# A two-direction WKV scan: value products summed in the output's accumulator, another form of the state step, the output copy on another engine

### What does this kernel compute?

```python
def wkv7_scan(r, w, k, v, kk, a, reverse):
    def step(state, inp):
        r_t, w_t, k_t, v_t, kk_t, a_t = inp
        sa = jnp.einsum('bhvk,bhk->bhv', state, -kk_t)
        state = (state * w_t[:, :, None, :] + sa[..., None] * (kk_t * a_t)[:, :, None, :]
                 + v_t[..., None] * k_t[:, :, None, :])
        return state, jnp.einsum('bhvk,bhk->bhv', state, r_t)
    xs = tuple(jnp.moveaxis(t, 1, 0) for t in (r, w, k, v, kk, a))
    _, ys = lax.scan(step, jnp.zeros((B, H, N, N), jnp.float32), xs, reverse=reverse)
    return jnp.moveaxis(ys, 0, 1)
```

### What does the change do?

`mask_v` no longer writes `G`; it writes the accumulator `Q` of the output, split by which half of the rows reads and which half of the accumulator is written, and `from_state` then adds to it. The tile `mv` and its copies are gone, `add_p` is a plain copy, and the output's copy is done by ScalarE (`keep_y`). The state step is an addition of `S` and `s0`, followed by a product with the decay. `mask_v` of chunk 1 and `cross_product` stand at other places in TensorE's order, and `whole_inverse` stands at the head of VectorE's turn.

```diff
--- before.py
+++ after.py
@@ -812,10 +812,9 @@
         xt_over = s.sb("wkv_xt_over", [P, H, BLK])
         half_inv = s.sb("wkv_half_inverse", [P, 2 * H, BLK])
         inv = s.sb("wkv_inverse", [P, 2 * H, CH])
-        mv = s.sb("wkv_mv", [P, 2, 2, H * CH])
         pp = s.sb("wkv_p", [P, H, CH])
         s0 = s.sb("wkv_state_decayed", [P, 2, RF, CH])
-        s1 = s.sb("wkv_state_decayed_twice", [P, 2, RF, CH])
+        s1 = s.sb("wkv_state_sum", [P, 2, RF, CH])
         y = s.sb("wkv_y_tile", [P, 2, H * CH])
         Q = s.ps("ps_wkv_q", [P, 2, 2, RF * CH])
         W = s.ps("ps_wkv_w", [P, H, CH])
@@ -824,9 +823,9 @@
         LV = s.ps("ps_wkv_levels", [P, 2, 2, H, BLK])
         G = s.ps("ps_wkv_g", [P, 2, 512])
         names = ("consts_in", "v_turned", "v_kept", "bk_turned", "bk_kept", "products", "lbm_ready", "nt_ready",
-                 "mv_full", "mv_kept", "lev_ready", "x_ready", "xt_ready", "xt_over", "x1_part", "xt_first",
+                 "lev_ready", "x_ready", "xt_ready", "xt_over", "x1_part", "xt_first",
                  "z_full", "z_kept", "xz_full", "half_full", "half_kept", "cross_full", "inv_parts", "inv_ready",
-                 "start_full", "p_ready", "u_full", "u_kept", "s_full", "y_full", "y_kept", "s1_ready", "s0_ready")
+                 "start_full", "p_ready", "u_full", "u_kept", "s_full", "y_full", "y_kept", "s_summed", "s0_ready", "mv_crossed")
         m = {n: s.sem("wkv_" + n) for n in names}
         ar_loaded = [s.sem(f"wkv_ar_loaded{b}") for b in range(AR)]
         bk_loaded = [s.sem(f"wkv_bk_loaded{b}") for b in range(BK)]
@@ -865,10 +864,10 @@
 
             return slice(2 * CH * c, 2 * CH * c + 2 * CH)
 
-        def decay(i, k, d, f):
+        def decay(i, k, d):
 
             n, to = where(i + k, d), 1 - chunk(k, d)
-            return consts["p_end"][:, d, f, 2 * n + to:2 * n + to + 1]
+            return consts["p_end"][:, d, :, 2 * n + to].unsqueeze(2).to_broadcast([P, RF, CH])
 
         heads = [(g, f) for f in range(RF) for g in range(2)]
         RUN_ENDS = (RUNS[0][1], RUNS[1][1])
@@ -951,7 +950,7 @@
             def turn_v(i):
                 pe.wait_ge(v_loaded, 64 * i + 64)
                 if i >= 1:
-                    pe.wait_ge(m["mv_kept"], 4 * i)
+                    pe.wait_ge(m["bk_kept"], 2 * i)
                 else:
                     pe.wait_ge(m["lbm_ready"], 4)
                 for d in range(2):
@@ -971,24 +970,28 @@
                         mm = nc.tensor.transpose(G[:, c, P * f:P * f + P], bk[:, i % BK, d, f, pair(c)], ident)
                 mm.then_inc(m["bk_turned"], 1)
 
-            def mask_v(i, k):
-
-                if k == 0:
-                    pe.wait_ge(m["bk_kept"], 2 * i + 2)
+            def mask_v(i, k, own_side):
+
+                if not own_side:
                     pe.wait_ge(m["v_kept"], 2 * i + 2)
+                    pe.wait_ge(m["y_kept"], 2 * i + k)
                 else:
-                    pe.wait_ge(m["mv_kept"], 4 * i + 2)
-                for g, f in heads:
+                    pe.wait_ge(m["mv_crossed"], 2 * i + k + 1)
+                for f in range(RF):
                     for d in range(2):
                         c = chunk(k, d)
                         r = 1 - c
-                        mm = nc.tensor.matmul(G[:, r, CH * hh(g, f):CH * hh(g, f) + CH], lbm[half(r), i % LB, 2 * d + c, slot(c, g, f)],
-                                              uv[half(r), i % 2, c, d, 2 * f + g], start=True, stop=True)
-                mm.then_inc(m["mv_full"], 1)
+                        g = r if own_side else 1 - r
+                        mm = nc.tensor.matmul(Q[:, g, d, CH * f:CH * f + CH], lbm[half(r), i % LB, 2 * d + c, slot(c, g, f)],
+                                              uv[half(r), i % 2, c, d, 2 * f + g], start=(not own_side and f == 0), stop=True, skip_group_check=True)
+                if not own_side:
+                    mm.then_inc(m["mv_crossed"], 1)
 
             def level_z(i, l):
                 pe.wait_ge(m["lev_ready"], LEVELS * i + l + 1)
                 pe.wait_ge(m["x_ready"], LEVELS * i + l)
+                if l == 1 and i >= 1:
+                    pe.wait_ge(m["half_kept"], i)
                 for d, f, c, b in level_tiles:
                     h = H * d + RF * b + f
                     mm = nc.tensor.matmul(LV[half(b), c, 0, RF * d + f], lev[half(c), l, h], x[half(c), i % 2, h], start=True, stop=True)
@@ -996,8 +999,6 @@
 
             def level_xz(i, l):
                 pe.wait_ge(m["z_kept"], 4 * i + l)
-                if l == 1 and i >= 1:
-                    pe.wait_ge(m["inv_ready"], i)
                 pe.wait_ge(m["xt_over"], 4 * i + l)
                 for d, f, c, b in level_tiles:
                     right = xt[half(c), i % 2, H * d + RF * b + f] if b == c else xt_over[half(b), RF * d + f]
@@ -1028,12 +1029,11 @@
             def from_state(i, k):
 
                 pe.wait_ge(m["s0_ready"], 2 * i + k + 1)
-                pe.wait_ge(m["y_kept"], 2 * i + k)
-                for n, (f, d) in enumerate((f, d) for f in range(RF) for d in range(2)):
+                for f, d in ((f, d) for f in range(RF) for d in range(2)):
                     c = chunk(k, d)
                     for g in range(2):
                         mm = nc.tensor.matmul(Q[:, g, d, CH * f:CH * f + CH], ar[half(g), i % AR, d, f, pair(c)], s0[half(g), c, f],
-                                              start=(n == 0), stop=True, skip_group_check=True)
+                                              start=False, stop=True, skip_group_check=True)
                 mm.then_inc(m["start_full"], 1)
 
             def from_values(i, k):
@@ -1087,9 +1087,9 @@
                 if inner:
                     idle(j, 24)
                     level_z(j + 1, 1)
-                    dense(j)
                     idle(j, 3)
                 if seq:
+                    cross_product(j)
                     from_state(j, 0)
                     fill(j, 3)
                 if inner:
@@ -1114,9 +1114,12 @@
                     level_xz(j + 1, 2)
                     dense(j)
                     idle(j, 3)
+                if seq:
+                    mask_v(j, 1, False)
                 if ahead:
                     products(j + 2, 0, 1)
                 if seq:
+                    mask_v(j, 1, True)
                     from_state(j, 1)
                     fill(j, 3)
                 if ahead:
@@ -1147,12 +1150,10 @@
                     level_xz(j + 1, 4)
                     dense(j)
                     idle(j, 3)
-                    mask_v(j + 1, 0)
+                    mask_v(j + 1, 0, False)
                     half_product(j + 1)
-                    dense(j)
+                    mask_v(j + 1, 0, True)
                     idle(j, 3)
-                    mask_v(j + 1, 1)
-                    cross_product(j + 1)
             fill(N - 1, 10)
 
         @block.scalar
@@ -1195,15 +1196,14 @@
                     ins = nc.scalar.mul(uv[half(c), i % 2, c, d], W[half(c)], -1.0)
                 ins.then_inc(m["u_kept"], 1)
 
-            def decay_again(i, k):
-                if k == 1 and i + 1 in RUN_ENDS:
-                    return
-                act.wait_ge(m["s0_ready"], 2 * i + k + 1)
+            def keep_y(i, k):
+                act.wait_ge(m["y_full"], 2 * i + k + 1)
+                if i >= 1:
+                    act.wait_ge(y_stored[k], 32 * i)
                 for d in range(2):
-                    c = chunk(k, d)
-                    for f in range(RF):
-                        ins = nc.scalar.mul(s1[:, 1 - c, f], s0[:, c, f], decay(i, k, d, f))
-                ins.then_inc(m["s1_ready"], 1)
+                    c = 1 - chunk(k, d)
+                    ins = nc.scalar.copy(y[half(c), k].rearrange("p (f g t) -> p g f t", f=RF, g=2), Q[half(c), :, d].rearrange("p g (f t) -> p g f t", f=RF))
+                ins.then_inc(m["y_kept"], 1)
 
             def keep_nt(i):
                 act.wait_ge(m["lbm_ready"], 4 * i + 4)
@@ -1215,12 +1215,6 @@
                                          lbm[half(c), i % LB].rearrange("p (d c) h t -> p d c h t", d=2)[:, :, c, :, CH * c:CH * c + CH])
                 ins.then_inc(m["nt_ready"], 1)
 
-            def keep_mv(i, k):
-                act.wait_ge(m["mv_full"], 2 * i + k + 1)
-                if i >= 1:
-                    act.wait_ge(m["y_kept"], 2 * (i - 1) + k + 1)
-                nc.scalar.copy(mv[:, k, 0], G[:, 0]).then_inc(m["mv_kept"], 1)
-
             def keep_half(i):
                 act.wait_ge(m["half_full"], i + 1)
                 nc.scalar.copy(half_inv[:].rearrange("p (d h) t -> p d h t", d=2), LV[:, :, 1]).then_inc(m["half_kept"], 1)
@@ -1231,14 +1225,13 @@
                     copy_over(j + 1, 1)
                     keep_z(j + 1, 1)
                 if seq:
-                    decay_again(j, 0)
                     keep_u(j, 0)
                 if inner:
                     copy_over(j + 1, 2)
```

(43 more changed lines are left out.)

### What does the profiler show before the change?

The page is one execution under the profiler, slowest core; times in us unless marked ns, Lnnn a source line. Parts: engine busy times, 40 slices in busy tenths (PEclk is TensorE's granted clock), DMA queues, the critical chain, the costliest instruction groups (busy, mean ns, idle before and its releaser), DMA issues. The chain is left out here.

```text
span 2595.5 us, 53626 instructions
## 1 busy us (share of the span) xinstructions
PE 2379.0 (92%) x22387; PEld 1896.0 (73%) x22387; DVE 1674.4 (65%) x2471; ACT 1105.1 (43%) x1933; POOL 793.6 (31%) x511
## 2 busy tenths in 40 slices
PE   4999999999997999999889799998999996999997
PEld 2778777788886888888878666666877884566664
DVE  4744468976563565656477566666886876666664
ACT  3310033344431565656455455553123221666664
POOL 2222245454442444544123200002200000545553
PEclk7999999999998998999999999999999997999998
DMA  7234434444434233322143611104756445999994
GB/s 302 100 134 138 139 109 150 146 143 143 147 123 168 60 101 88 89 77 77 49 144 101 164 34 32 30 12 158 240 159 225 167 146 222 340 347 327 329 309 102
DMA packets 196193, 394.07 MB, mean 152 GB/s; under 512 B 39856, under 2 KB 105168, under 8 KB 182896
## 3 DMA queue, kind: packets, MB, share of 16 engines
q1 hardware_dynamic: 173776, 322.58, 37.1%
q0 software_dynamic: 12960, 36.59, 5.1%
q10 hardware_dynamic: 9216, 31.46, 3.0%
HBM read 294.57 MB, written 106.48 MB: 155 GB/s over the span
## 5 line engine op out<-in xcount | busy, mean ns | idle before, releaser
L99 PE MATMUL ps_in<-h_t_low,w_in_high 128*128 128x512 f32 x960 | 381.3, 397 | 0.0
L100 PE MATMUL ps_in<-h_t_high,w_in_low 128*128 128x512 f32 x960 | 374.2, 390 | 0.0
L101 PE MATMUL ps_in<-h_t_high,w_in_high 128*128 128x512 f32 x960 | 373.9, 390 | 0.0
L99 PEld LDWEIGHTS ps_in<-h_t_low,w_in_high 128*128 128x128 f32 x960 | 180.4, 188 | 47.6 <-issue 9.3
L1269 POOL TENSOR_TENSOR wkv_levels<-wkv_nt,level_mask 128x1024 f32<-128x1024 f32 x60 | 140.7, 2364 | 231.9 <-ACT wkv_nt L1214 231.9
L101 PEld LDWEIGHTS ps_in<-h_t_high,w_in_high 128*128 128x128 f32 x960 | 180.2, 188 | 38.3
L100 PEld LDWEIGHTS ps_in<-h_t_high,w_in_low 128*128 128x128 f32 x960 | 180.4, 188 | 34.8
L508 ACT COPY p_row<-ps_in 128x512 f32<-128x512 f32 x72 | 42.1, 589 | 288.3 <-PE ps_in L101 244.5
L330 POOL CAST w_in_high<-w_in_tile 128x1024 fp32r<-128x1024 f32 x40 | 47.9, 1198 | 340.4 <-PE ps_in L101 339.1
L3106 PE MATMUL ps_xy<-w_tile,hidden_turned 128*128 128x512 f32 x272 | 125.1, 603 | 12.1 <-DMA w_tile<-in_w 10.8
L2243 POOL TENSOR_TENSOR fin_y<-fin_y 128x1024 f32<-128x1024 f32 x6 | 15.6, 2600 | 363.6 <-DMA fin_y<-wkv_y 363.6
(11 more groups left out here) (432 smaller groups left out, 6288.9 us busy)
## 6 DMA issues: line engine op xcount, KB each, us to landing
merged_t<-in_w SPq DMA_DIRECT2D x36, 1024.0 KB, 11.4
w_tile<-in_w SPq DMA_DIRECT2D x34, 1024.0 KB, 14.6
w_now<-in_w SPq DMA_DIRECT2D x30, 1024.0 KB, 13.9
wkv_in<-front_area SPq DMA_DIRECT2D x24, 1024.0 KB, 5.0
w_in_tile<-in_w_in SPq DMA_DIRECT2D x40, 512.0 KB, 3.6
front_area<-in_w_ada SPq DMA_DIRECT2D x8, 2048.0 KB, 9.5
p_t<-p_mixed ACTq DMA_DIRECT2D x24, 512.0 KB, 3.3
gates<-p_mixed ACTq DMA_DIRECT2D x16, 768.0 KB, 4.0
```

The lines of the kernel that those rows point to most:

```text
L99: nc.tensor.matmul(out, w[0], x[1], start=start, stop=False)
L100: nc.tensor.matmul(out, w[1], x[0], start=False, stop=False)
L101: return nc.tensor.matmul(out, w[0], x[0], start=False, stop=stop)
```

### How fast was the old version?

| what | value |
|---|---|
| time, median of three executions | 2588.1 us |
| profiled execution: its span | 2595.5 us |
| profiled execution: mean granted TensorE clock | 0.963 |
| TensorE / VectorE / ScalarE / GpSimd busy, whole span | 92% / 65% / 43% / 31% |
| scan: start of the first and of the last of the 12 pairs of inverse sums (L1332) | 873.9 and 1267.2 us |
| one stretch of the scan, 1090 to 1125 us (35.00 us, clock 1.00): TensorE / VectorE / ScalarE / GpSimd busy | 32.84 / 23.45 / 21.81 / 17.73 us |
| the stretch 981 to 1018 us (37.00 us, clock 0.82): TensorE busy | 34.72 us |
| VectorE, 64x512: `add_p` L1341 and `add_y` L1351, mean of one (two in a call) | 689 ns each |
| VectorE: `next_state` L1374, mean of one (eight in a call) | 275 ns |
| ScalarE: `decay_again` L1205, mean of one (eight in a call) | 339 ns |
| ScalarE: 64x512 from the accumulator, `keep_u` L1195, mean of one | 592 ns |
| copies of `mv`: VectorE L1365 and ScalarE L1222, mean of one (two in a block) | 692 and 586 ns |

### What was predicted before the run?

TensorE's own work and waits were taken to bound the scan. A new wait of 5 us over eleven blocks, partly swallowed by issue gaps, with about 2 us leaving and entering at the ends, gave 3 us more: 2591 us, range 2578 to 2602.

### Did it help?

Change in run time: +0.62%.

| | kernel before | changed kernel |
|---|---|---|
| median time | 2592.88 us (7 executions, 2587.62 to 2598.94) | 2610.05 us (7 executions, 2604.31 to 2622.34) |
| ratio | 1 | 1.0062, 95% interval 1.0039 to 1.0084 |
| mean granted TensorE clock of the timed executions | 0.969 (17 other executions of it) | 0.965 |
| profiled execution: span | 2595.5 us | 2602.5 us |
| profiled execution: last copy of the scan's output ends | 1286.8 us | 1304.7 us |

The kernel became slower by 0.6%, about 16 us. The profiled execution of the changed kernel is the fastest of its seven. Between the two profiles the scan ends 17.9 us later and the span is only 7.0 us longer; the rest of the kernel takes 1308.7 us before and 1297.8 us after. The change does not touch that rest, and in the other profiles of this study it takes 1300.4 to 1307.4 us, so the scan is where to look.

A forecast was written before the change was run, and what follows sets the result against it.

The forecast's parts named there:

- TensorE's fixed order bounds the scan; the copies are off the path: Scan at full clock: TensorE busy 32.84 of 35.00 us, VectorE 23.45, ScalarE 21.81; copies of mv cost TensorE nothing.
- TensorE's work moves and does not shrink: TensorE keeps the same 16 products of each mask_v, moved to mid-turn and behind the next level.
- half_product will wait 0.45 us in each block, 5 us in all: Block's end: transposed inverse ready 1.43 us after level_xz, only 1.00 us of mask_v ahead; 5 us over eleven blocks.
- One wait is new: TensorE in the scan: the only added wait is half_product's for the last transposed inverse, some 0.45 us each block.
- Part of the new wait may be swallowed by issue gaps: TensorE at half_product: existing issue gaps may absorb part of the 5 us over eleven blocks; no size given.
- At the ends of the scan, about 2 us leave one block and enter another: About 2 us leave the last inverse block; as much enters the last sequential block, ahead of from_state.
- The sum of 3 us: Whole kernel: new half_product wait, scan ends and possible issue-gap absorption together add 3 us, giving 2591 us.
- the rival that ended faster: Kept values and transposed inverses come earlier, 5.5 us of waits vanish, clock stays up: about 2580 us; faster had chance 0.28.
- The relief of the other engines might shorten the wait for the kept values: Scan: less VectorE and ScalarE work could bring kept values earlier, removing TensorE's 5.5 us of waits over ten blocks.

### Why was the prediction wrong?

The main cause: summing the value products in the output's accumulator. With that sum and the output's copy undone, and the state's new form and the moved crossing product left in, the kernel takes 1.0004 of the time before (0.9988 to 1.0019); the full change takes 1.0062. With the sum kept and the copy back on VectorE it takes 1.0082, so the copy on ScalarE is not to blame. The runs do not separate the sum from what came with it: the splitting of `mask_v` into halves and its place in the middle of the turn were undone together with it.

How the sum costs time, as far as it is shown. The products used to go to a tile of their own and could be made anywhere ahead of their use; two pieces of 2.00 us each stood at the end of a block and covered two round trips, the transposed inverse and the kept half inverse. In the accumulator they depend on the copy of the previous chunk's output, so one piece moved into the middle of the turn. In the trace TensorE, busy for some 32 of 34 us in a block, then stands still in two new places: 4.8 us for the transposed inverse and 4.1 us for the copied output, over eleven blocks. And its clock is at half for longer: about 51 us of the eleven blocks, 31 us before.

Step by step:

- *TensorE's fixed order bounds the scan; the copies are off the path.* Borne out. VectorE and ScalarE lost 30.1 and 28.1 us of work in the profile, and the kernel gained nothing.
- *TensorE's work moves and does not shrink.* Nearly: two `mask_v` were 2 x 2.00 us in a block, and as four halves they are 1.11 + 1.11 + 1.11 + 1.04 = 4.37 us.
- *half_product will wait 0.45 us in each block, 5 us in all.* Borne out: 0.44 to 0.52 us, 4.8 us in ten blocks.
- *One wait is new.* This is the step that failed first. There are two. The diff shows the second: the moved `mask_v` waits for the kept output of the chunk before. The prediction saw that copy ahead of `from_state` for the last block of the scan alone. The trace shows 0.46 us for it in a block at full clock, 4.1 us in all.
- *Part of the new wait may be swallowed by issue gaps,* which brought 5 us down to 3. It was not: the waits are there in full, and the issue pauses were some 17 us before and 18.2 us after.
- *At the ends of the scan, about 2 us leave one block and enter another.* The second half is not borne out: behind the last `half_product` the scan takes 24.29 us before and, with the sum kept and the crossing product put back, 24.33 us at full clock; the 27.11 us of the changed kernel are at a clock of 0.87. Up to the first `half_product` it is 2.7 us shorter in the profile (49.39 after 52.11 us), part of that a better clock (0.90 after 0.87).
- *The sum of 3 us took the clock as unchanged;* a better clock stood only in the rival that ended faster. This failed too, and the other way round. The timed executions have a mean granted clock of 0.965, those of the kernel before 0.969, which over 2,600 us is 2 x 0.004 x 2600 = 21 us more at half clock. At about half a us lost for each, an estimate from products that take 1.98 us at full and 3.68 us at half clock, that is some 10 us. The timed executions themselves give less. At a clock of 0.964 to 0.966, three of the changed kernel took 2609.5 us in the mean, nine of the kernel before, from other series, 2598.1 us, and four with the sum undone 2598.3 us. So some 11 of the 16 us stay at an equal clock, of the size of the 9.9 us by which the pauses grew in the trace (the two new waits are 8.9 us), and some 5 us are left for the clock. That split is an estimate from few executions, and the two parts are not independent.
- *The relief of the other engines might shorten the wait for the kept values.* It did not: 6.4 us in ten waits after, 5.6 us in nine before.

The clock, in the rows of the changed kernel: one stretch at half and one at full clock, the granted clock being the number behind GpSimd's:

```profile
1167.00:1179.50 12.50, 11.78 (x260) 11.01 (x257) 4.87 (x7) 1.27 (x2) 8.62 (x5) 0.50 0.05 12
1181.00:1223.00 42.00, 35.56 (x1179) 33.18 (x1179) 23.02 (x30) 22.61 (x37) 17.40 (x9) 1.00 0.33 94
```

These are the two levels, 1.2 and 2.4 GHz. Each of the eight falls in the scan of the changed kernel stands within some 5 us behind pauses of TensorE that add up to 0.78 to 2.2 us, mostly of issue; none stands behind a long idle stretch. The Trainium skill describes such a case for another kernel, in bf16 ("TensorE: Matmul & The Clock Gate", section "A second HAM failure mode: psum-queue depth-cycling"): short pauses between groups of products can make the clock go to and fro. The falls behind 0.78 to 2.2 us of pauses agree with it. Such pauses are not enough by themselves: behind two of the three longest, 1.9 us up to 1198.2 us and 1.6 us up to 1047.7 us, the clock stayed at 1.00 for the next 10 us.

What stays open. With both new waits covered by work that is needed anyway, and nothing added, the kernel still took 1.0072 (1.0049 to 1.0096): the waits were gone, issue pauses (in which TensorE waits for nothing that the profile shows) had grown from 18.2 to 29.2 us, the total of the pauses was unchanged (36.8 after 37.9 us), and the clock was lower still, 0.961. With both waits filled by products that nobody reads, which take longer than the waits, it took 1.0089. So the two waits are how the loss shows in the trace, and removing them is not enough to win it back. What TensorE stands still for in "issue", and why the mean clock is lower in every kernel that has the sum (0.961 to 0.965) than in those that have not (0.966 to 0.969, ranges that nearly touch), is not shown by these runs. Neither was it tried to give the sum a second accumulator tile.

### What carries over to other kernels?

Where one engine's fixed order bounds the time, ask of each piece of its work what round trip over other engines it covers; a sum moved into a shared accumulator saves copies on engines that had room, takes away that freedom of place, and binds the next product to the copy of the last. Read every wait in the diff as a possible pause of the bounding engine, not only the one that looks new. And where single blocks take 34 or 41 us by the granted clock, compare the mean clock of many executions and not one trace, and don't count on filled pauses to bring it back.

### What did the runs show of the hardware?

Filling a pause with products that nobody reads did not raise the clock: mean 0.964 in the changed kernel with both new waits filled (0.965 without), and 0.966 in the kernel before with its longest regular wait filled (0.969 without).

The new product of the state with its decay, on VectorE, has two operands in SBUF, and its time depends on GpSimd. The pair of them takes 0.76 us while GpSimd is idle, and 2.93 us where GpSimd starts a product of its own between the start of the first (1121.47 us) and that of the second (1121.81 us). VectorE, two places of the changed kernel:

```profile
1106.20 0.76 DVE L1350 TENSOR_TENSOR wkv_state_decayed<-wkv_state_sum,p_end 128x256 f32<-128x256 f32 x2
...
1121.47 2.93 DVE L1350 TENSOR_TENSOR wkv_state_decayed<-wkv_state_sum,p_end 128x256 f32<-128x256 f32 x2
```

GpSimd at the second of them:

```profile
1121.73 2.38 POOL L1263 TENSOR_TENSOR wkv_levels<-wkv_nt,level_mask 128x1024 f32<-128x1024 f32 x1 [18.42 <-ACT wkv_nt L1214]
```

The Trainium skill states the rule ("SBUF — State Buffer", section "Who interferes with whom"): a VectorE instruction with two inputs in SBUF contends with a GpSimd instruction that reads SBUF, and the one that comes second waits until the other is done. The trace agrees: 2.93 us against 0.76 us, and the pair ends at 1124.40 us, 0.29 us behind the GpSimd product. It shows no cost in this kernel's time: TensorE's list of waits has none for the state, and with this form alone, and the crossing product moved, the ratio was 1.0004.
